# Normalization tiles and projection units in one interleaved pipeline, and a logarithm with an exponential in place of a square root with a reciprocal

## The chip, the cores and the metric

One Trainium2 chip, all eight of its NeuronCores, one program on every core with different data. Each core has a matrix engine (TensorE, in the profile PE, with its weight loads as PEld), a vector engine (VectorE, DVE), an activation engine (ScalarE, ACT), a general engine (GpSimd, POOL), and a queue for data transfers (SyncE, SP); GpSimd issues transfers too. The metric is the device time of the slowest core in microseconds (us).

## The reference

One layer of a bidirectional encoder over two prompts of 4096 positions and four samples of 2048, width 2048. Cut to what the change touches:

```python
def _rmsnorm(x, gain):
    xf = x.astype(jnp.float32)
    y = xf * lax.rsqrt(jnp.mean(xf * xf, axis=-1, keepdims=True) + RMS_EPS) * gain.astype(jnp.float32)
    return y.astype(x.dtype)

def _layer(x, rms_gain, w_in, q_norm_gain, k_norm_gain, w_fourier, w_out):
    B, S, _ = x.shape
    h = _rmsnorm(x, rms_gain)
    proj = jnp.einsum('bsd,de->bse', h, w_in)
    A, F = ATTN_WIDTH, FOURIER_WIDTH
    q, k, v, g_a, u_f, g_f = jnp.split(proj, [A, 2 * A, 3 * A, 4 * A, 4 * A + F], axis=-1)
    q = _partial_rope(_rmsnorm(q.reshape(B, S, N_HEADS, HEAD_DIM), q_norm_gain))
    k = _partial_rope(_rmsnorm(k.reshape(B, S, N_HEADS, HEAD_DIM), k_norm_gain))
    v = v.reshape(B, S, N_HEADS, HEAD_DIM)
    attn = _dilated_attention(q, k, v).reshape(B, S, A)
    attn = attn * jax.nn.silu(g_a.astype(jnp.float32))
    four = _fourier_mix(u_f, w_fourier) * jax.nn.silu(g_f.astype(jnp.float32))
    mix = jnp.concatenate([attn, four], axis=-1).astype(x.dtype)
    return x + jnp.einsum('bse,ed->bsd', mix, w_out)
```

## The kernel before, in words

Each core owns 2048 positions. For keys, values and the Fourier branch it also computes what it needs of positions that it doesn't own: 1024 halo positions and 2048 others, both handed in as `x_ext`. The program runs in stages, with a barrier after each (every engine waits for every semaphore):

1. **Norm of x_ext**, 24 tiles of 128 rows (`phase_norm`). A tile is loaded into one of three buffers `xt` on SP; ACT squares it with a running sum into `ss` and takes the root; DVE takes the reciprocal and multiplies into `xn` (bf16); PE transposes `xn` in 16 pieces of 128x128 into two PSUM buffers `ptb`; ACT copies one half, DVE the other, into `hT` (features on partitions).
2. **Projections of the others** (`phase_proj`, own=False): 12 units of 256 columns of `w_in`, four each of k, v and u, in this order. GpSimd issues the load of a unit's weights three units ahead into `wbf`. A k or v unit is 4 blocks of 16 matmuls of 512 columns; a u unit is 16 items of 16 matmuls of 256 columns. Each block accumulates in one of four PSUM buffers `pacc`.
3. **Norm of x_own**, 16 tiles. 4. **Projections of the own positions**, 24 units: q, k, v, ga, u, gf, with 8 blocks a unit (u: 16 items).
5. Attention, 6. the DFT of the Fourier branch, 7. the output projection. These three are the same in both kernels.

After the matmuls a q or k block goes through: ACT squares into `sq`; PE sums over the head by a matmul with ones into `pss`; ACT takes the root into `rs`; DVE takes the reciprocal of the whole 128x512 tile; DVE scales into `ot`; PE swaps the rope halves by a matmul into `ppq`; GpSimd and DVE form the two rope products (`t1`, `t2`), GpSimd adds them, and SP stores `ot` to KS or QS. A v, ga or gf block is one ACT operation and a store; a u item is one ACT copy into `ub` (others), or two DVE operations (own), with a store for every eight items.

Every engine and queue works in program order. The order comes from `run_pipeline`: an item is a list of stages, and stage s of item b is written out in step b + skew[s]; within a step lower stages come first. Waits are put in by `fw`, which tracks who last wrote and read each buffer. All DMAs but the weight loads are issued on SP, so a load written behind a store is issued only when what is stored is ready.

Of the kernel before, what the change touches and what calls it, by code (L numbers as in the profile page):

```python
# [172 lines left out]
def build(debug=False):  # L173
# [33 lines left out]
    with ExitStack() as st:  # L207
# [74 lines left out]
        def phase_norm(x_src, hT, ntiles):  # L282
            with ExitStack() as s2:
                NXT = 3
                xt = [SB(s2, "xt%d" % i, [128, DM], F32) for i in range(NXT)]
                r_xt = [fw.res() for _ in range(NXT)]
                junk = SB(s2, "junk", [128, DM], BF16)
                r_junk = fw.res()
                xn = [SB(s2, "xn%d" % i, [128, DM], BF16) for i in range(NXT)]
                r_xn = [fw.res() for _ in range(NXT)]  # L290
                gb = SB(s2, "gb", [128, DM], F32)
                r_gb = fw.res()
                ss = [SB(s2, "ss%d" % i, [128, 1], F32) for i in range(NXT)]
                r_ss = [fw.res() for _ in range(NXT)]
# [1 line left out]
                r_ptb = [fw.res() for _ in range(6)]
                ld(gb[:], rms_g.broadcast_to([128, DM]), [r_gb], key="gb")
                items = []
                for t in range(ntiles):
                    sl = t % NXT  # L300

                    def s0(t=t, sl=sl):
                        ld(xt[sl][:], x_src[128 * t:128 * t + 128, :], [r_xt[sl]], key="xt%d" % sl)

                    def s1(t=t, sl=sl):
                        actv(junk[:], xt[sl][:], AF.Square, [r_xt[sl]], [r_junk, r_ss[sl]], accum=ss[sl][:])
                        actv(ss[sl][:], ss[sl][:], AF.Sqrt, [r_ss[sl]], [r_ss[sl]], scale=1.0 / DM, bias=EPS)
                        recip(ss[sl][:], ss[sl][:], [r_ss[sl]], [r_ss[sl]])
                        stt(xn[sl][:], xt[sl][:], ss[sl][:], gb[:], ALU.mult, ALU.mult,
                            [r_xt[sl], r_ss[sl], r_gb], [r_xn[sl]])  # L310

                    def s2_(t=t, sl=sl):
                        for half in range(2):
                            bi = (2 * t + half) % 6
                            for c in range(8):
                                cc = 8 * half + c
                                tr(ptb[bi][:, c, :], xn[sl][:, cc * 128:(cc + 1) * 128], ident[:],
                                   [r_xn[sl], r_const], [r_ptb[bi]], inc=(c == 7))

                    def s3(t=t, sl=sl):  # L320
                        for half in range(2):
                            bi = (2 * t + half) % 6
                            cp(act if half == 0 else dve, hT[:, 8 * half:8 * half + 8, 128 * t:128 * t + 128],
                               ptb[bi][:], [r_ptb[bi]], [])

                    items.append([s0, s1, s2_, s3])
# [639 lines left out]
```

How the kernel before makes its waits and increments, by code:

```python
    def _wait(self, eng, ev):  # L81
        if ev is None:
            return
        if eng.is_pe and ev.sid == eng.sid:
            return
        if eng.seen.get(ev.sid, 0) >= ev.val:
            return
        eng.seen[ev.sid] = ev.val
        sem, val = ev.sem, ev.val
        eng.prog.append(lambda h: h.wait_ge(sem, val))
# [18 lines left out]
    def op(self, eng, fn, reads=(), writes=(), inc=True):  # L109
        self._deps(eng, reads, writes)
        eng.nins += 1
        if inc:
            eng.count += 1
            ev = Ev(eng.sem, eng.count, eng.sid)
            sem = eng.sem
            eng.prog.append(lambda h: fn(h).then_inc(sem, 1))
        else:
            ev = Ev(eng.sem, eng.count + 1, eng.sid)
            eng.prog.append(lambda h: fn(h))
        self._commit(ev, reads, writes)
        return ev
# [1 line left out]
    def dma(self, q, out, in_, reads=(), writes=(), key=None, **kw):  # L123
        self._deps(q, reads, writes)
        if key not in self.dsems:
            self.dsems[key] = self.new_sem("d_" + key)
            self.dcount[key] = 0
        sem = self.dsems[key]
        self.dcount[key] += 16
        ev = Ev(sem, self.dcount[key], self.sid(sem))
        q.nins += 1
        q.prog.append(lambda h: h.dma_start(out=out, in_=in_, **kw).then_inc(sem, 16))
        self._commit(ev, reads, writes)
        return ev
```

## Time and profile before

| | |
|---|---|
| median of 2 runs | 2172.84 us (2171.18 to 2174.49) |
| the profiled execution | 2192.85 us; its span 2191.3 us on core 6, the slowest |
| busy: PE, DVE, ACT, POOL | 84%, 39%, 24%, 13% of the span |
| chain that ended last, by engine | PE 59%, DVE 19%, DMA 9%, issue 6%, ACT 3%, SPq 3% |
| spans of the eight cores | 2151.1 to 2191.3 us, granted clock 0.916 to 0.956 |

The profile is one execution on its slowest core, 20 us over the median. Busy shares are means over stages that have different limits; the chain of waits, followed through time, tells which engine ends each stage. The granted clock is a share of full speed: 1.00 is 2.4 GHz and 0.50 is 1.2 GHz.

### The profile page before, as it was taken

Reading aid. Unit: us, or ns where it says so; the run is one execution under the profiler, and the core shown is the slowest. Engines: PE = TensorE matmul, PEld = TensorE weight load, DVE = VectorE, ACT = ScalarE, POOL = GpSimd, SP = SyncE. Lnnn points to the kernel's source line nnn. Section 1 sums busy time; section 2 is a strip of 40 time slices with the busy share of each in tenths; the row PEclk is TensorE's granted clock in tenths of the full one; section 3 lists DMA queues with packets and bytes.
Section 4 is the critical chain, followed back from the end, with each engine's and each line's share of the span. In section 5 each row is a group of like instructions: output and inputs, shape, how many; then the busy total and the mean of one; then the engine's idle time right before and its main releaser. Section 6 shows DMA issues by size and latency. Waiting matters only on the chain.

```text
span 2191.3 us, 33547 instructions; the slowest of 8 cores (2151.1 to 2191.3 us)
## 1 busy us (share of the span) xinstructions
PE 1830.5 (84%) x12481; PEld 1155.3 (53%) x12568; DVE 857.3 (39%) x888; ACT 518.3 (24%) x923; POOL 275.3 (13%) x217
## 2 busy tenths in 40 slices
PE   1468999258888889999999788878837999999999
PEld 0333488233333334446864477766635787754443
DVE  1769100369999950002420166656601111112211
ACT  2742122352222211110001144554501111100000
POOL 0005200004554530000000000010010000000000
PEclk9569999559999999999999899999968999999988
DMA  9846921972232324445751411211089362158443
GB/s 175 268 131 111 164 58 40 226 196 44 46 67 46 66 61 77 75 77 118 155 112 38 153 67 59 79 68 69 1 143 199 89 162 77 40 89 203 153 130 118
DMA packets 262143, 232.84 MB, mean 106 GB/s; under 512 B 42208, under 2 KB 235872, under 8 KB 254432
## 3 DMA queue, kind: packets, MB, share of 16 engines
q1 hardware_dynamic: 170128, 184.03, 27.9%
q0 software_dynamic: 91856, 46.66, 17.2%
q8 instruction: 103, 1.69, 0.3%
q14 instruction: 56, 0.46, 0.1%
HBM read 218.60 MB, written 58.72 MB: 127 GB/s over the span
## 4 chain that ended last, share of the span: by engine, by line
PE 59%; DVE 19%; DMA 9%; issue 6%; ACT 3%; SPq 3%; DVEq 0%; POOL 0%; ACTq 0%; POOLq 0%
PE ps_pacc L212 28%; DVE sb_rs L240 12%; PE ps_px L212 9%; PE ps_py L212 9%; PE ps_psc L212 6%; SPq L132 3%; DMA sb_xt<-x_own 2%; DMA sb_xt<-x_ext 2%; DVE sb_t L228 2%; PE ps_pnum L212 2%; PE ps_pden L212 2%; DMA sb_xr<-x_own 2%; DVE sb_xn L231 2%; DVE sb_Vd L237 1%; ACT sb_junk L225 1%
## 5 line engine op out<-in xcount | busy, mean ns | idle before, releaser
L212 PE MATMUL ps_pacc<-sb_hT,sb_wbf 128*128 128x512 bf16 x3010 | 677.2, 381 | 11.5 <-DVE sb_ot L231 5.8
L212 PEld LDWEIGHTS ps_pacc<-sb_hT,sb_wbf 128*128 128x128 bf16 x3072 | 301.0, 98 | 358.4 <-issue 9.2
L212 PE MATMUL ps_px<-sb_TB,sb_sdb 128*128 128x256 bf16 x2048 | 236.3, 280 | 48.5 <-DMA sb_sdb<-SDS 43.8
L240 DVE RECIPROCAL sb_rs<-sb_rs 128x512 f32<-128x512 f32 x80 | 267.5, 3343 | 23.3 <-ACT sb_rs L225 23.3
L212 PEld LDWEIGHTS ps_px<-sb_TB,sb_sdb 128*128 128x128 bf16 x2048 | 205.2, 100 | 78.7 <-issue 49.6
L212 PE MATMUL ps_py<-sb_wo,sb_mixT 128*128 128x512 bf16 x1003 | 239.6, 403 | 6.2 <-DVE sb_yo L228 3.9
L212 PE MATMUL ps_pacc<-sb_wbf,sb_hT 128*128 128x256 bf16 x2048 | 223.9, 273 | 0.0
L212 PEld LDWEIGHTS ps_pacc<-sb_wbf,sb_hT 128*128 128x128 bf16 x2048 | 200.4, 98 | 23.6
L215 PE MATMUL ps_ptb<-sb_ident,sb_xn 128*128 128x128 bf16 x640 | 74.6, 309 | 156.8 <-DVE sb_xn L231 78.2
L212 PE MATMUL ps_psc<-sb_qT,sb_kT 128*128 128x128 bf16 (+1 forms) x552 | 171.3, 350 | 23.0 <-ACT sb_PT L225 22.8
L212 PEld LDWEIGHTS ps_py<-sb_wo,sb_mixT 128*128 128x128 bf16 x1024 | 104.6, 102 | 141.0 <-issue 67.4
L225 ACT ACTIVATE sb_PT<-ps_psc 128x384 bf16<-128x384 f32 (+2 forms) x280 | 129.0, 464 | 162.7 <-PE ps_pden L212 120.7
L228 DVE TENSOR_TENSOR sb_ub<-ps_pacc,sb_uo 128x256 bf16<-128x256 f32 x128 | 48.6, 419 | 277.4 <-PE ps_pacc L212 277.3
L215 PEld LDWEIGHTS ps_ptb<-sb_ident,sb_xn 128*128 128x128 bf16 x640 | 65.1, 143 | 166.0 <-issue 166.0
L212 PE MATMUL ps_psc<-sb_mk,sb_ident 128*128 128x128 bf16 (+1 forms) x552 | 138.8, 262 | 0.0
L212 PE MATMUL ps_pnum<-sb_PT,sb_Vd 128*128 128x128 bf16 x768 | 123.5, 227 | 13.3 <-DVE sb_accN L237 13.3
L132 POOL DMA_DIRECT2D sb_wbf<-w_in x36 | 42.2, 1173 | 687.8 <-PE ps_pacc L212 351.3
L212 PE MATMUL ps_pden<-sb_PT,sb_ones 128*128 128x128 bf16 x768 | 123.4, 227 | 0.0
L228 DVE TENSOR_TENSOR sb_yo<-ps_py,sb_xr 128x512 f32<-128x512 f32 x64 | 44.1, 691 | 202.1 <-PE ps_py L212 155.1
L228 POOL TENSOR_TENSOR sb_ot<-sb_t 32x512 bf16<-32x512 f32 x80 | 100.5, 1256 | 177.9 <-DVE sb_t L228 177.4
L237 DVE CAST sb_XS<-ps_px 128x512 bf16<-128x512 f32 x32 | 22.1, 691 | 254.9 <-PE ps_px L212 254.9
L225 ACT ACTIVATE sb_sq<-ps_pacc 128x512 bf16<-128x512 f32 x80 | 47.8, 597 | 301.0 <-PE ps_pacc L212 293.6
(47 smaller groups left out, 1530.5 us busy)
## 6 DMA issues: line engine op xcount, KB each, us to landing
sb_wbf<-w_in POOLq DMA_DIRECT2D x36, 1024.0 KB, 11.1
sb_xt<-x_ext SPq DMA_DIRECT2D x24, 1024.0 KB, 6.7
sb_xt<-x_own SPq DMA_DIRECT2D x16, 1024.0 KB, 10.2
sb_TB<-dft SPq DMA_DIRECT2D x16, 1024.0 KB, 9.5
...
```

Of the source, the lines that this page charges most:

```text
L132: q.prog.append(lambda h: h.dma_start(out=out, in_=in_, **kw).then_inc(sem, 16))
L212: return fw.op(pe, lambda h: h.matmul(out, lhsT=lhsT, rhs=rhs, start=start, stop=stop), R, W, inc)
L215: return fw.op(pe, lambda h: h.transpose(out=out, in_=in_, identity=idn), R, W, inc)
L225: return fw.op(act, lambda h: h.activation(out=out, in_=in_, func=func, **kw), R, W)
L228: return fw.op(eng, lambda h: h.tensor_tensor(out=out, in0=a, in1=b, op=op), R, W)
L231: return fw.op(dve, lambda h: h.scalar_tensor_tensor(out=out, in0=in0, scalar=scalar, in1=in1, op0=op0, op1=op1), R, W)
L237: return fw.op(eng, lambda h: h.tensor_copy(out=out, in_=in_), R, W)
L240: return fw.op(dve, lambda h: h.reciprocal(out=out, in_=in_), R, W)
```

## The change

The norm of the tiles and the projections of the others become one list of items for `run_pipeline`, which now takes a skew for each item. The order of units is u, k, v. Sixteen tiles of the others (`n_oth`) come first, from the fifth on each followed by a u item; then the remaining 52 u items with a halo tile (`n_halo`) after every sixth; then 32 k and v blocks with one own tile (`n_own`) after every second. The halo has a buffer of its own, `hT_h`; the own tiles overwrite `hT_oo` when the u items have read it. The barrier between them goes; one barrier is left ahead of the own projections. PSUM now holds both kinds at once: `pacc` has three buffers (four before), `pss` and `ppq` one each (two), `ptb` three (six), and both halves of a tile use the same one, so the second half's transposes wait for the first half's copy. `xt` has two buffers (three), `sq`, `rs`, `t1`, `t2` two (three). In every q and k block the square root and the reciprocal become ACT's Ln and Exp with scale -0.5. The two rope tables are loaded ahead of the first tile.

```diff
-        def run_pipeline(items, skew):
-            n = len(items)
-            ns = len(skew)
-            for step in range(n + max(skew)):
-                for s in range(ns):
-                    b = step - skew[s]
-                    if 0 <= b < n and s < len(items[b]) and items[b][s] is not None:
-                        items[b][s]()
+        def run_pipeline(items, skew=None):
+            norm = [it if isinstance(it, tuple) else (it, skew) for it in items]
+            n = len(norm)
+            maxs = max(max(sk[:len(st)]) for st, sk in norm)
+            for step in range(n + maxs):
+                for s in range(8):
+                    for b in range(max(0, step - maxs), min(n, step + 1)):
+                        st, sk = norm[b]
+                        if s < len(st) and st[s] is not None and sk[s] == step - b:
+                            st[s]()
...
-                NXT = 3
-                xt = [SB(s2, "xt%d" % i, [128, DM], F32) for i in range(NXT)]
...
-                ptb = [PS(s2, "ptb%d" % i, [128, 8, 128], BF16) for i in range(6)]
...
-                                    actv(rs[p][:], pss[p2][:], AF.Sqrt, [r_pss[p2]], [r_rs[p]], scale=1.0 / 128, bias=EPS)
-                                    recip(rs[p][:], rs[p][:], [r_rs[p]], [r_rs[p]])
-                                    stt(ot[o][:], pacc[a][:], gain[:], rs[p][:], ALU.mult, ALU.mult,
-                                        [r_pacc[a], r_rs[p], r_const], [r_ot[o]])
...
-                run_pipeline(items, [0, 0, 1, 1, 2, 2])
-                fw.barrier()
+        NSKEW = [0, 1, 2, 3, 4]
+        PSKEW = [0, 0, 1, 1, 2, 2]
...
-            units_o = [("k", i, 1024 + 256 * i) for i in range(4)] + \
-                      [("v", i, 2048 + 256 * i) for i in range(4)] + \
-                      [("u", i, 4096 + 256 * i) for i in range(4)]
-            prefetch_units(units_o, wbfA, r_wbfA)
-            phase_norm(x_ext, hT, 24)
-            phase_proj(hT, units_o, rope_oth, False, wbfA, r_wbfA)
...
+            hT_oo = SB(sA, "hT_oo", [128, 16, NT], BF16)
+            hT_h = SB(sA, "hT_h", [128, 16, 1024], BF16)
+            r_hToo = [fw.res() for _ in range(16)]
+            r_hTh = [fw.res() for _ in range(8)]
...
+            pacc = [PS(sA, "pacc%d" % i, [128, 512], F32) for i in range(3)]
+            pss = [PS(sA, "pss%d" % i, [128, 512], F32) for i in range(1)]
+            ppq = [PS(sA, "ppq%d" % i, [128, 512], F32) for i in range(1)]
+            ptb = [PS(sA, "ptb%d" % i, [128, 8, 128], BF16) for i in range(3)]
...
+            units_e = [("u", i, 4096 + 256 * i) for i in range(4)] + \
+                      [("k", i, 1024 + 256 * i) for i in range(4)] + \
+                      [("v", i, 2048 + 256 * i) for i in range(4)]
...
+                    def s0(sl=sl, rows=rows):
+                        ld(xt[sl][:], x_src[rows, :], [r_xt[sl]], key="xt%d" % sl)
+                    def s1(sl=sl, sn=sn):
+                        actv(junk[:], xt[sl][:], AF.Square, [r_xt[sl]], [r_junk, r_ss[sl]], accum=ss[sl][:])
+                        actv(ss[sl][:], ss[sl][:], AF.Sqrt, [r_ss[sl]], [r_ss[sl]], scale=1.0 / DM, bias=EPS)
+                        recip(ss[sl][:], ss[sl][:], [r_ss[sl]], [r_ss[sl]])
+                        stt(xn[sn][:], xt[sl][:], ss[sl][:], gb[:], ALU.mult, ALU.mult,
+                            [r_xt[sl], r_ss[sl], r_gb], [r_xn[sn]])
+                    def trh(half, sn=sn, bi=bi):
+                        for c in range(8):
+                            cc = 8 * half + c
+                            tr(ptb[bi][:, c, :], xn[sn][:, cc * 128:(cc + 1) * 128], ident[:],
+                               [r_xn[sn], r_const], [r_ptb[bi]], inc=(c == 7))
+                    def evh(half, t=t, bi=bi):
+                        cp(act if half == 0 else dve, hT_buf[:, 8 * half:8 * half + 8, 128 * t:128 * t + 128],
+                           ptb[bi][:], [r_ptb[bi]], [r_hT[t]])
+                    def s2_(trh=trh):
+                        trh(0)
+                    def s3(trh=trh, evh=evh):
+                        evh(0)
+                        trh(1)
+                    def s4(evh=evh):
+                        evh(1)
+                    out.append(([s0, s1, s2_, s3, s4], NSKEW))
...
+                                mm(pacc[a][:], wbf[sl][:, c, 128 * sub:128 * sub + 128],
+                                   hsrc[:, c, 512 * b:512 * b + 512],
+                                   c == 0, c == 15, [r_wbf[sl]] + rtiles, [r_pacc[a]], inc=(c == 15))
...
+                                actv(rs[p][:], pss[0][:], AF.Ln, [r_pss[0]], [r_rs[p]], scale=1.0 / 128, bias=EPS)
+                                actv(rs[p][:], rs[p][:], AF.Exp, [r_rs[p]], [r_rs[p]], scale=-0.5)
+                                stt(ot[o][:], pacc[a][:], gain[:], rs[p][:], ALU.mult, ALU.mult,
+                                    [r_pacc[a], r_rs[p], r_const], [r_ot[o]])
...
+                            out.append(([s0, s1, s2_, s3, s4, s5], PSKEW))
...
+                NS, NO = 2, 5
...
+                NXT = 2
+                A1["xt"] = [SB(sX, "xt%d" % i, [128, DM], F32) for i in range(NXT)]
...
+                n_oth = norm_items(x_ext, 1024, 16, hT_oo, r_hToo, A1)
+                n_halo = norm_items(x_ext, 0, 8, hT_h, r_hTh, A1)
+                n_own = norm_items(x_own, 0, 16, hT_oo, r_hToo, A1)
+                u_items = []
+                for g in range(0, 4):
+                    u_items += unit_items(g, PE_)
+                kv_items = []
+                for g in range(4, 12):
+                    kv_items += unit_items(g, PE_)
+                items = []
+                ui = 0
+                for t in range(16):
+                    items.append(n_oth[t])
+                    if t >= 4:
+                        items.append(u_items[ui])
+                        ui += 1
+                hi = 0
+                while ui < len(u_items):
+                    items.append(u_items[ui])
+                    ui += 1
+                    if ui % 6 == 0 and hi < 8:
+                        items.append(n_halo[hi])
+                        hi += 1
+                while hi < 8:
+                    items.append(n_halo[hi])
+                    hi += 1
+                oi = 0
+                for j, it in enumerate(kv_items):
+                    items.append(it)
+                    if j % 2 == 1 and oi < 16:
+                        items.append(n_own[oi])
+                        oi += 1
+                while oi < 16:
+                    items.append(n_own[oi])
+                    oi += 1
+                run_pipeline(items)
+                for g in range(12, 12 + NW - 1):
+                    load_unit(g)
+                fw.barrier()
...
+                PO_ = post_bufs(sY, rope_own, NT, True)
+                items = []
+                for g in range(12, len(all_units)):
+                    items += unit_items(g, PO_)
+                run_pipeline(items)
+                fw.barrier()
```

On **SP**, where the k blocks of the others are, before: the loads of the tiles stand together ahead of all stores (these are the last of `x_ext`, and the first stores of k).

```order
L132 DMA sb11_xt0<-x_ext 128x2048
L132 DMA sb12_xt1<-x_ext 128x2048
L132 DMA sb13_xt2<-x_ext 128x2048
L132 DMA sb28_cosT<-rope_oth 32x2048
L132 DMA sb29_sinT<-rope_oth 32x2048
L132 DMA KS<-sb36_ot0 128x512 x2
L132 DMA KS<-sb37_ot1 128x512 x2
L132 DMA KS<-sb38_ot2 128x512 x2
```

On **SP** at the same blocks, now: own tiles' loads alternate with the stores of two blocks.

```order
L132 DMA sb20_xt0<-x_own 128x2048
L132 DMA KS<-sb35_ot0 128x512 x2
L132 DMA KS<-sb36_ot1 128x512 x2
L132 DMA sb21_xt1<-x_own 128x2048
L132 DMA KS<-sb37_ot2 128x512 x2
L132 DMA KS<-sb38_ot3 128x512 x2
L132 DMA sb20_xt0<-x_own 128x2048
```

What moved: each load of an own tile now stands behind the four stores of a pair of k blocks.

On **DVE** in the k blocks, before: reciprocal, scaling, rope product, over and over.

```order
L240 RECIPROCAL sb33_rs0<-sb33_rs0 128x512
L231 SCALAR_TENSOR_TENSOR sb39_ot3<-ps54_pacc3,sb5_kg_t,sb33_rs0 128x512
L228 TENSOR_TENSOR sb46_t2_2<-ps57_ppq0,sb29_sinT 32x512
L240 RECIPROCAL sb34_rs1<-sb34_rs1 128x512
L231 SCALAR_TENSOR_TENSOR sb40_ot4<-ps51_pacc0,sb5_kg_t,sb34_rs1 128x512
```

On **DVE** there now, for two blocks and one own tile (`ss1`, `xn1` and the copy to `hT_oo` are the tiles').

```order
L228 TENSOR_TENSOR sb42_t2_0<-ps16_ppq0,sb30_sinT 32x512
L240 RECIPROCAL sb26_ss1<-sb26_ss1 128x1
L231 SCALAR_TENSOR_TENSOR sb23_xn1<-sb21_xt1,sb26_ss1,sb28_gb 128x2048
L237 COPY sb6_hT_oo<-ps17_ptb0 128x8x128
L228 TENSOR_TENSOR sb43_t2_1<-ps16_ppq0,sb30_sinT 32x512
L231 SCALAR_TENSOR_TENSOR sb39_ot4<-ps14_pacc2,sb5_kg_t,sb33_rs0 128x512
L231 SCALAR_TENSOR_TENSOR sb35_ot0<-ps12_pacc0,sb5_kg_t,sb34_rs1 128x512
```

What moved: the wide reciprocal is gone, and the second block's rope product `t2_1` stands behind the tile's normalization.

On **PE** among the u items, before: blocks of 16 matmuls and nothing else.

```order
L212 MATMUL ps51_pacc0<-sb8_wbf1,sb6_hT 128x256 x16
L212 MATMUL ps52_pacc1<-sb8_wbf1,sb6_hT 128x256 x16
L212 MATMUL ps53_pacc2<-sb8_wbf1,sb6_hT 128x256 x16
L212 MATMUL ps54_pacc3<-sb8_wbf1,sb6_hT 128x256 x16
L212 MATMUL ps51_pacc0<-sb8_wbf1,sb6_hT 128x256 x16
```

On **PE** there now, around one halo tile (`ptb1` holds its transposes).

```order
L212 MATMUL ps13_pacc1<-sb9_wbf1,sb6_hT_oo 128x256 x16
L215 MATMUL ps19_ptb2<-sb1_ident,sb24_xn2 128x128 x8
L212 MATMUL ps14_pacc2<-sb9_wbf1,sb6_hT_oo 128x256 x16
L215 MATMUL ps19_ptb2<-sb1_ident,sb24_xn2 128x128 x8
L212 MATMUL ps12_pacc0<-sb9_wbf1,sb6_hT_oo 128x256 x16
```

What moved: the 16 transposes of a tile come in two halves with one u item between them; the first half stands behind the second u item after the tile's place in the list.

## Rows read from the trace of the kernel before

**Rows 1.** Windows by stage: stretch and length, engines' busy us (instructions), granted clock, DMA share, GB/s.
```profile
27.00:140.00 113.00, 44.77 (x384) 39.20 (x386) 74.12 (x72) 75.53 (x97) 0.00 (x0) 0.63 0.75 235
140.00:276.00 136.00, 122.01 (x539) 53.21 (x549) 74.27 (x48) 26.51 (x48) 47.52 (x40) 0.98 0.73 126
...
388.00:481.00 93.00, 29.83 (x256) 26.17 (x258) 49.56 (x48) 49.49 (x64) 3.43 (x3) 0.51 0.88 232
481.00:792.00 311.00, 261.68 (x1141) 110.33 (x1164) 289.21 (x186) 69.05 (x127) 155.76 (x131) 0.99 0.30 55
```

**Rows 2.** Chain of waits in time, own q and k: start us, length us, what.
```profile
481.20 9.29 PE ps_pacc L212 x31
491.76 3.36 DVE sb_rs L240
...
793.74 3.36 DVE sb_rs L240
```

**Rows 3.** Timeline of ACT, blocks of 512 columns without a wait on PE's side.
```profile
912.71 0.60 ACT L225 ACTIVATE sb_ot<-ps_pacc 128x512 bf16<-128x512 f32 x1 [2.86 <-PE ps_pacc L212]
916.16 0.60 ACT L225 ACTIVATE sb_ot<-ps_pacc 128x512 bf16<-128x512 f32 x1 [2.86 <-PE ps_pacc L212]
```

**Rows 4.** Timeline of ACT, u items of the others.
```profile
301.86 0.37 ACT L236 CAST sb_ub<-ps_pacc 128x256 bf16<-128x256 f32 x1 [1.37 <-PE ps_pacc L212]
303.61 0.37 ACT L236 CAST sb_ub<-ps_pacc 128x256 bf16<-128x256 f32 x1 [1.38 <-PE ps_pacc L212]
```

**Rows 5.** Groups by line: count, busy us, mean ns of one, idle before it.
```profile
L225 ACT ACTIVATE sb_sq<-ps_pacc 128x512 bf16<-128x512 f32 x80 | 47.8, 597 | 301.0 <-PE ps_pacc L212 293.6 <-remote 7.4
L225 ACT ACTIVATE sb_rs<-ps_pss 128x512 f32<-128x512 f32 x80 | 47.3, 592 | 0.0
L231 DVE SCALAR_TENSOR_TENSOR sb_ot<-ps_pacc,sb_qg_t,sb_rs 128x512 bf16<-128x512 f32 x32 | 24.0, 750 | 5.2 <-DVE sb_rs L240 4.7
L228 DVE TENSOR_TENSOR sb_t<-ps_ppq,sb_sinT 32x512 f32<-32x512 f32 x80 | 53.5, 669 | 0.2
L228 POOL TENSOR_TENSOR sb_ot<-sb_t 32x512 bf16<-32x512 f32 x80 | 100.5, 1256 | 177.9 <-DVE sb_t L228 177.4 <-POOL sb_t L228 0.5
L236 ACT COPY sb_hT<-ps_ptb 128x1024 bf16<-128x1024 bf16 x40 | 39.8, 997 | 4.6 <-PE ps_ptb L215 4.6
L237 DVE COPY sb_hT<-ps_ptb 128x1024 bf16<-128x1024 bf16 x40 | 27.2, 683 | 2.1 <-PE ps_ptb L215 2.1
L225 ACT ACTIVATE sb_accD<-sb_accD 128x2048 f32<-128x2048 f32 x16 | 30.6, 1915 | 3.3 <-DVE sb_accD L228 2.6
L225 ACT ACT_TABLE_LOAD x3 | 3.8, 1283 | 59.9 <-DMA sb_xt<-x_ext 39.0 <-PE ps_psc L212 18.0 <-PE ps_pacc L212 2.9
```

**Rows 6.** Timeline of one tile of the norm of x_ext, from the square on.
```profile
99.56 1.91 ACT L225 ACTIVATE sb_junk<-sb_xt 128x2048 bf16<-128x2048 f32 x1
...
101.65 0.20 ACT L225 ACTIVATE sb_ss<-sb_ss 128x1 f32<-128x1 f32 x1
...
102.22 2.35 DVE L231 SCALAR_TENSOR_TENSOR sb_xn<-sb_xt,sb_ss,sb_gb 128x2048 bf16<-128x2048 f32 x1
...
104.83 1.86 PE L215 MATMUL ps_ptb<-sb_ident,sb_xn 128*128 128x128 bf16 x16 [1.34 <-DVE sb_xn L231]
```

**Rows 7.** Loads: issues by line (KB each, us to landing).
```profile
sb_xt<-x_ext SPq DMA_DIRECT2D x24, 1024.0 KB, 6.7
sb_xt<-x_own SPq DMA_DIRECT2D x16, 1024.0 KB, 10.2
```

**Rows 8.** Chain of waits in time: the first load of a tile and the last.
```profile
27.26 11.71 DMA sb_xt<-x_ext
...
467.83 4.71 DMA sb_xt<-x_own
```

**Rows 9.** Windows as in rows 1: the norm of x_ext once running, the last stretch.
```profile
56.00:140.00 84.00, 39.17 (x336) 34.32 (x338) 63.95 (x64) 63.62 (x82) 0.00 (x0) 0.50 0.72 233
...
2089.00:2187.00 98.00, 97.29 (x367) 40.57 (x373) 15.90 (x23) 0.00 (x0) 0.00 (x0) 0.81 0.39 125
```

More of the change, by code:

```diff
@@ L279, in ldw @@
         def ldw(out, in_, W=(), key=None):
             return fw.dma(pool, out, in_, (), W, key=key)
-        def phase_norm(x_src, hT, ntiles):
-            with ExitStack() as s2:
-                NXT = 3
-                xt = [SB(s2, "xt%d" % i, [128, DM], F32) for i in range(NXT)]
[L286 to L294, printed above, removed]
-                ptb = [PS(s2, "ptb%d" % i, [128, 8, 128], BF16) for i in range(6)]
[L296 to L326, printed above, removed]
-                run_pipeline(items, [0, 1, 2, 3])
-                fw.barrier()
@@ L517, in build, with load_unit @@
                       [("gf", i, 5120 + 256 * i) for i in range(4)]
-            prefetch_units(units_w, wbfA, r_wbfA)
-            phase_norm(x_own, hT, 16)
-            phase_proj(hT, units_w, rope_own, True, wbfA, r_wbfA)
+            all_units = [(k, i, c, False) for (k, i, c) in units_e] + [(k, i, c, True) for (k, i, c) in units_w]
+            cnt = {"acc": 0, "pp": 0, "ot": 0, "nt": 0, "ptb": 0}
+            def load_unit(g):
+                kind, idx, col0, own = all_units[g]
+                sl = g % NW
+                ldw(wbf[sl][:], w_in[:, col0:col0 + 256].rearrange("(c p) n -> p c n", p=128),
+                    [r_wbf[sl]], key="wbf%d" % sl)
@@ new lines, in build, with norm_items @@
+            for g in range(NW - 1):
+                load_unit(g)
+            def norm_items(x_src, row0, ntiles, hT_buf, r_hT, A1):
+                xt, r_xt, xn, r_xn, ss, r_ss = A1["xt"], A1["r_xt"], A1["xn"], A1["r_xn"], A1["ss"], A1["r_ss"]
+                junk, r_junk, gb, r_gb = A1["junk"], A1["r_junk"], A1["gb"], A1["r_gb"]
+                NXT = len(xt)
+                out = []
+                for t in range(ntiles):
+                    sl = cnt["nt"] % NXT
+                    sn = cnt["nt"] % len(xn)
+                    cnt["nt"] += 1
+                    bi = cnt["ptb"] % NPTB
+                    cnt["ptb"] += 1
+                    rows = slice(row0 + 128 * t, row0 + 128 * t + 128)
+                    def s0(sl=sl, rows=rows):
[22 more added lines that the diff above has]
+                    out.append(([s0, s1, s2_, s3, s4], NSKEW))
+                return out
@@ L522, in build @@
+            with ExitStack() as sY:
+                PO_ = post_bufs(sY, rope_own, NT, True)
[4 more added lines that the diff above has]
+                fw.barrier()
         with ExitStack() as sM:
```

304 lines of the change are left out of this document (152 added, 152 removed).

## The prediction

> **What bounds the kernel now.** I read the chain of waits in time first, then the windows by stage, then single blocks and tiles. Up to the attention the chain has three kinds of stretch. In the two norm stages it runs through tile loads and DVE: PE is busy 45 of 113 us and 30 of 93 us, at a clock of 0.63 and 0.51 [rows 1]. In the own q and k blocks it hops from one wide reciprocal to the next, 64 of them from 491.76 to 793.74, 4.79 us apart [rows 2], with PE busy 262 of 311 us [rows 1]. All else is PE at full pace: 3.45 us a block of 16 matmuls of 512 columns [rows 3], 1.75 us a u item [rows 4]. So before the attention some 230 us pass without projections, and a q or k block has 0.9 us of slack in PE. Attention, DFT and output projection are untouched; the own v, ga, u and gf units were PE-bound and stay so.
>
> **The own q and k blocks.** The reciprocal goes. ACT gets an Exp of the size of its root, 0.59 [rows 5], and then has 0.60 + 2 x 0.59 = 1.78 us a block; DVE keeps 0.75 + 0.67 = 1.42. PE needs 3.45 and two single matmuls at 3.45/16 = 0.22, so 3.88. With one `pss` and one `ppq` the chain behind a block's matmuls must fit: square done at 0.7, Ln 1.3, Exp 1.9, scaling 2.8, rope product 3.5, and `ppq` is written anew at 4.1. It fits by 0.6, so PE sets the pace: 64 x (4.79 - 3.88) = **58 us won**. The bounds are 64 (PE paying nothing for the single matmuls' buffers) and 30 (0.45 us of new waits a block).
>
> **The fused stretch.** Its end is the start of the own projections, 481 us before [rows 2]. Three parts.
>
> (a) Sixteen tiles of the others. Their first load landed at 39.0 before [rows 8]; two rope tables now stand ahead of it, the second waiting for the first, so I start the first square at 43. From a square to the normalized tile is 5.0 us, to the transposes 5.25 [rows 6]. With two `xt` buffers in place of three, two tiles cost 5.0 + 0.35 + the load's landing. A load took 4.7 alone [rows 8] and 6.7 in the median of the norm of x_ext [rows 7], so 5.0 to 6.0 us a tile; I take 5.7. 43 + 15 x 5.7 + 5 + 3.5 (the 13th tile's load stands on SP behind the store of the eighth u item) = **137**; ends 126 and 142. Twelve u items hide in it.
>
> (b) 51 u items, 89 us, and eight halo tiles. Say the item before a tile ends at E. ACT copies it (0.37), squares, DVE normalizes: transposes from E + 5.8, but PE has only two items to do, to E + 3.5, and idles 2.3. The first half takes 0.93 [rows 6]. The second half uses the same `ptb` and waits until ACT has copied the next item and then the first half (0.37 + 1.00 [rows 5] and hops): 1.65 idle, then 0.93. So 5.8 us a tile, 46 for eight. Loads come late on top: SP issues a tile's load behind the last store of u, one for every eight items. Two of the eight tiles stand right behind a store (8 us late each), two have a lead of two items (2.4 each): 21. With 3.5 for the last tile of (a): 89 + 3.5 + 46 + 21 = **160**; from 139 (no load late) to 180 (loads of 10.2 us, the median of the norm of x_own, where weights were loaded too [rows 7]).
>
> (c) 32 k and v blocks with 16 own tiles. In the k part a loop closes that the profile of before doesn't have. On SP the next tile's load stands behind the stores of a pair; the second store waits for GpSimd's sum, that for the rope product on DVE, and that stands on DVE behind this tile's normalization, which waits for this tile's load. So **no load starts before the tile ahead of it is normalized**, though there are two buffers. The loop: 0.2 to start, 5.0, a table load of 1.28 (below), DVE's copy 0.68, product 0.67, sum 1.26 [rows 5], hops 0.4, two issues 0.7, and the landing. I take 5.5 for that, near the lone load, since weights are in flight a third of the time: 15.7 us a pair, between 14.9 and 20.4. PE's own round with its waits for ACT is shorter: 6.9 for two blocks, 1.86 transposes, 0.66 single matmuls, and 1.28 + 0.59 + 0.59 + 1.00 + 0.4 for Ln, Exp and copy: 13.3. A first square 10.8 us after the last u item and seven loops make 121. In the v part a store waits for ACT alone, so a load starts 1.5 us after a pair's matmuls: 6.9 + 1.86 + 1.2 for the half's copy + 1.4 for the tile = 11.4, seven times, plus 5.3 to get there: 85. The last tile comes after all blocks with nothing beside it: 1.5 + 5.5 + 5.25 + two halves with copies 4.0 + 0.5 = 17. **223** in all, from 205 to 275.
>
> Tables: the trace has three loads of 1.28 us in all, and the attention's end alternates Ln with Exp (x16) without one [rows 5]. So own q and k blocks should need none, but in the k part a tile's root stands between the logarithms, hence two a pair, one of them in the loop. The Trainium skill (ScalarE: Activation LUTs, section "Table sets: the hidden batching unit") has this as a rule against such mixing: batch activations by set; and Ln and Exp share a set, which the trace agrees with. Its section "What ACT_TABLE_LOAD costs" adds a drain of about 1.38 us to a switch, which no row here shows; by it seven loops would add 10 us and the sum below would be 2164.
>
> **The sum.** 137 + 160 + 223 = 520, 39 us later than 481. The barrier ahead of it costs before what it costs after, and the first weights are loaded by then. 39 - 58 = -19 against the profiled execution's 2192.85: 2174. That execution is 20 us over the median of 2172.84, as its last stretch ran at 0.81 of the clock [rows 9]; I carry the difference over: **2154**, a ratio of 0.991. Two per cent is 43 us, about what a measurement of this kernel can tell from no change. So: no change, within 2%. Its own range, from the ends above taken half together, is 2130 to 2200.
>
> **The rivals.**
>
> 1. *The queue doesn't bind: loads come in time.* For it: 1 MB alone lands in 4.7 us, and GpSimd and DVE have time to spare. Against: the order on SP and DVE is fixed. Then (b) is 139, k pairs take 13.3 and v pairs 10.1, the end 12: 10.8 + 93 + 5.3 + 71 + 12 = 192, and 137 + 139 + 192 = 468; -13 - 58: 2102.
>
> 2. *It overlaps as drawn*, PE waiting for nothing after (a): 137 + 89 + 32 x 3.45 + 16 x 0.22 x 2 + 25 tiles x 1.8 = 388, and 12 for the last tile: 400; -81 - 58: 2034. The waits of (b) speak against it; they follow from one `ptb` for both halves and one step between load and square.
>
> 3. *Slower: TensorE stays at its lower level in the fused stretch.* In the norm of x_ext, busy 39 of 84 us, it was granted 0.50, 1.2 GHz, throughout [rows 9]; in the k part by my sum PE works 9.4 of 15.7 us with 8 us of near idleness between pairs. At 1.2 GHz a block takes 6.9 us and a u item 3.5: (a) some 14 us more, (b) 45 (the waits there are covered then), k pairs 20.8 and v pairs 17.3, so 36 and 41. Throughout, that is 136 and 2290. It turns to slower by 2% (2216) when 46% of the stretch runs at 1.2 GHz. Against: between u items and v blocks PE is busy three quarters of the time, and in the own q and k stage, busy 84%, the clock was 0.99 [rows 1].
>
> 4. *The clock of 0.81 in own q and k.* The last stretch had it with PE busy 97 of 98 us [rows 9]; q and k blocks become as dense. 64 x 3.88/0.81 = 307, what the reciprocal cost: 58 lost, 2212.
>
> 5. *Ln and Exp don't stay in one table here*, the change of root then doing little of what it says: two loads a block, ACT 1.78 + 2.57 = 4.35, 64 x 0.47 = 30: 2184.
>
> **How the numbers follow.** Forecast 0.57, rivals 0.18, 0.06, 0.10, 0.05, 0.04. Faster by over 2%: the second rival, most of the first, and 0.05 of the forecast's lower end, 0.26. Slower by over 2%: most of the third and some of the fourth, 0.10. Within: 0.64. The range reaches down to the first rival and up to the fourth, 2100 to 2212, and leaves out the second and most of the third.
>
> **What would show it.** Right: own projections' first matmul near 520; on SP, waits of tile loads for GpSimd's sums in the k part, squares there some 15.7 us apart; q and k blocks 3.9 apart with no RECIPROCAL of `rs`; about 17 more table loads. Wrong: squares in the k part 13 us apart or less (first rival), u items 3.5 us apart (third), table loads in the hundred (fifth). What I trust least is the landing time of a load among weights and stores: 1 us of it is 7 us in k, 4 in v, 8 in (a) and 4 in (b).

## The result, and the profile after

The changed kernel took 2199.57 us (median of 11 runs), the kernel before 2175.68 (10 runs beside them): a ratio of 1.011, interval 1.009 to 1.013. It is slower, by 24 us, where the prediction had 19 us faster. The time lies within the 2% that the forecast called no change, but on the other side of the kernel before. Runs in which one die was slowed are left out of the ratios.

The profiled execution took 2190.78 us, its slowest core a span of 2189.3. Its groups of matmuls, with the first and last start in us, give the two edges of the change: k blocks of the others begin at 316.7, the own projections at 563.2.

```profile
L212 PE MATMUL ps_pacc<-sb_hT_oo,sb_wbf x2560: 377/379/635, 563.2 to 1258.6; 128*128 128x512 bf16 x197
L212 PE MATMUL ps_pacc<-sb_hT_h,sb_wbf x512: 378/379/635, 316.7 to 545.8; 128*128 128x512 bf16 x171
```

The own projections began at 481.2 before [rows 2], so the fused stretch is 82 us longer, where 39 was forecast. From their first matmul to their last it is 695 us now; before, with the last one at 1234.6, it was 753: the 58 us that were forecast. 82 - 58 = 24, all of the result. (The two profiled executions differ by 2 us only, because the one before lost 26 us more behind its own projections, in stages that are the same in both kernels: its output projection had a granted clock of 0.91, the one of now 1.00.)

The windows by stage (columns as in rows 1; own q and k is the sixth row) show the fused stretch in its three parts: the tiles of the others to 159, u items and halo tiles to 317, and k blocks to 444 and v blocks to 566 with the own tiles:

```profile
0.00:43.00 43.00, 0.00 (x0) 0.00 (x0) 0.00 (x0) 0.00 (x0) 4.91 (x8) 1.00 0.97 127
43.00:159.00 116.00, 59.75 (x564) 48.60 (x565) 50.48 (x48) 56.94 (x83) 1.15 (x1) 0.94 0.47 159
159.00:317.00 158.00, 105.76 (x849) 85.88 (x847) 25.65 (x24) 40.48 (x78) 2.28 (x2) 0.81 0.36 88
317.00:444.00 127.00, 93.93 (x429) 41.77 (x428) 42.63 (x53) 73.02 (x97) 42.96 (x36) 0.84 0.60 137
444.00:566.00 122.00, 74.14 (x379) 36.03 (x378) 28.83 (x28) 34.78 (x48) 5.89 (x5) 0.79 0.63 140
566.00:824.00 258.00, 257.28 (x1186) 116.20 (x1185) 85.63 (x128) 112.39 (x195) 160.28 (x135) 0.99 0.37 68
824.00:1259.00 435.00, 434.96 (x2522) 246.46 (x2520) 48.34 (x128) 56.44 (x94) 15.57 (x14) 1.00 0.45 89
```

PE was busy 262 of 311 us in own q and k [rows 1] and is now busy 257 of 258. In the fused stretch it is busy 106 of 158, 94 of 127 and 74 of 122 us, at clocks of 0.81, 0.84 and 0.79. In the chain of waits a block of own q and k now begins every 3.88 us, where it was 4.79 [rows 2]:

```profile
601.34 3.45 PE ps_pacc L212 x16
605.22 3.45 PE ps_pacc L212 x16
609.11 3.45 PE ps_pacc L212 x16
```

One halo tile, in time order over the engines. PE waits 8.8 us for a tile whose load came late, the u item behind it takes 3.37 us in place of 1.75 [rows 4], then the second half waits 1.58 us for ACT's copy of the first:

```profile
190.51 2.35 DVE L231 SCALAR_TENSOR_TENSOR sb_xn<-sb_xt,sb_ss,sb_gb 128x2048 bf16<-128x2048 f32 x1
...
193.01 1.01 PE L215 MATMUL ps_ptb<-sb_ident,sb_xn 128*128 128x128 bf16 x8 [8.83 <-DVE sb_xn L231]
...
193.82 3.37 PE L212 MATMUL ps_pacc<-sb_wbf,sb_hT_oo 128*128 128x256 bf16 x16
197.34 0.37 ACT L236 CAST sb_ub<-ps_pacc 128x256 bf16<-128x256 f32 x1 [6.43 <-PE ps_pacc L212]
197.60 1.02 ACT L236 COPY sb_hT_h<-ps_ptb 128x1024 bf16<-128x1024 bf16 x1
...
198.77 0.61 PE L215 MATMUL ps_ptb<-sb_ident,sb_xn 128*128 128x128 bf16 x8 [1.58 <-ACT sb_hT_h L236]
```

The waits of PE from 160 to 318 (total, times, longest) are over all eight:

```profile
PE ps_ptb L215 <- DVE sb_xn L231: 39.6, 8, 10.4
PE ps_ptb L215 <- ACT sb_hT_h L236: 12.6, 8, 1.6
```

In the k part SP waits for GpSimd's sums before it can store and then load (waits of SP from 159 to 560, columns as above):

```profile
SPq L90 <- POOL sb_ot L228: 107.0, 16, 13.0
```

In the v part the timelines of SP, ACT and PE, read together, show a loop. SP issues a load at 450.72; ACT's square waits for it until 458.68; behind the square stand the copies of two v blocks, whose matmuls PE had ended at 455.55; only then can SP issue their four stores, and behind these, at 463.95, the next load.

```profile
450.72 0.34 SPq L132 DMA_DIRECT2D sb_xt<-x_own  x1
461.95 1.84 SPq L132 DMA_DIRECT2D VS<-sb_ot  x4
463.95 0.34 SPq L132 DMA_DIRECT2D sb_xt<-x_own  x1
```

```profile
448.48 7.07 PE L212 MATMUL ps_pacc<-sb_hT_h,sb_wbf 128*128 128x512 bf16 x32
...
458.68 1.91 ACT L225 ACTIVATE sb_junk<-sb_xt 128x2048 bf16<-128x2048 f32 x1 [10.79 <-DMA sb_xt<-x_own]
...
460.97 1.07 ACT L236 CAST sb_ot<-ps_pacc 128x512 bf16<-128x512 f32 x2
```

### The profile page after: what moved, and what is told of

It is laid out like the page before. It is cut to its first block, busy times and chain, and to the rows that moved or that the text cites. A ratio compares the mean times of both kernels' runs of the same rounds, so it can differ in the third digit from the quotient of the medians.

```text
span 2189.3 us, 33575 instructions; the slowest of 8 cores (2167.2 to 2189.3 us)
## 1 busy us (share of the span) xinstructions
PE 1830.5 (84%) x12568; PEld 1149.3 (52%) x12568; DVE 596.1 (27%) x808; ACT 589.2 (27%) x1020; POOL 275.7 (13%) x217
## 4 chain that ended last, share of the span: by engine, by line
PE 70%; DMA 10%; ACT 6%; DVE 6%; issue 4%; SPq 3%; POOL 1%; DVEq 0%; ACTq 0%; POOLq 0%
PE ps_pacc L212 36%; PE ps_py L212 10%; PE ps_px L212 9%; PE ps_psc L212 6%; DMA sb_xt<-x_own 3%; SPq L132 3%; DMA sb_xt<-x_ext 3%; ACT sb_junk L225 2%; DVE sb_xn L231 2%; PE ps_pnum L212 2%; PE ps_pden L212 2%; DVE sb_Vd L237 1%; PE ps_ptb L215 1%; DMA sb_TB<-dft 1%; PE ps_pf L212 1%
## 5 line engine op out<-in xcount | busy, mean ns | idle before, releaser
L212 PE MATMUL ps_pacc<-sb_hT_oo,sb_wbf 128*128 128x512 bf16 x2560 | 566.2, 380 | 1.1 <-DVE sb_hT_oo L237 1.1
L212 PEld LDWEIGHTS ps_pacc<-sb_hT_oo,sb_wbf 128*128 128x128 bf16 x2560 | 251.1, 98 | 304.6 <-issue 4.9
L212 PE MATMUL ps_pacc<-sb_wbf,sb_hT_oo 128*128 128x256 bf16 x2048 | 248.4, 286 | 1.5 <-DVE sb_hT_oo L237 1.5
L212 PEld LDWEIGHTS ps_pacc<-sb_wbf,sb_hT_oo 128*128 128x128 bf16 x2048 | 208.5, 102 | 33.6 <-issue 1.7
L212 PE MATMUL ps_py<-sb_wo,sb_mixT 128*128 128x512 bf16 x1024 | 221.2, 379 | 0.8 <-DVE sb_mixT L228 0.8
L215 PEld LDWEIGHTS ps_ptb<-sb_ident,sb_xn 128*128 128x128 bf16 x640 | 46.6, 112 | 231.6 <-issue 230.5
L212 PE MATMUL ps_pacc<-sb_hT_h,sb_wbf 128*128 128x512 bf16 x512 | 134.9, 427 | 0.0
L225 ACT ACTIVATE sb_ot<-ps_pacc 128x512 bf16<-128x512 f32 x64 | 38.2, 597 | 290.5 <-PE ps_pacc L212 290.5
L225 ACT ACTIVATE sb_junk<-sb_xt 128x2048 bf16<-128x2048 f32 x40 | 76.4, 1911 | 124.8 <-DMA sb_xt<-x_own 77.3
L212 PEld LDWEIGHTS ps_pnum<-sb_PT,sb_Vd 128*128 128x128 bf16 x768 | 81.5, 106 | 36.0 <-issue 14.7
```

Of the source, the lines that this page charges most:

```text
L212: return fw.op(pe, lambda h: h.matmul(out, lhsT=lhsT, rhs=rhs, start=start, stop=stop), R, W, inc)
L215: return fw.op(pe, lambda h: h.transpose(out=out, in_=in_, identity=idn), R, W, inc)
L225: return fw.op(act, lambda h: h.activation(out=out, in_=in_, func=func, **kw), R, W)
```

## The experiments

Ratios are to the kernel before, with the 95% interval; "less" and "more" against the changed kernel go by the difference of ratios times 2176 us.

### The two parts of the change by themselves

In q and k blocks of the kernel before:

```diff
-actv(rs[p][:], pss[p2][:], AF.Sqrt, ..., scale=1.0 / 128, bias=EPS)
-recip(rs[p][:], rs[p][:], ...)
+actv(rs[p][:], pss[p2][:], AF.Ln, ..., scale=1.0 / 128, bias=EPS)
+actv(rs[p][:], rs[p][:], AF.Exp, ..., scale=-0.5)
```

> The kernel before with Ln and Exp in place of Sqrt and the wide reciprocal in every q and k block, nothing fused. If the own q and k term of the prediction is right by itself, 64 own blocks go from 4.79 to about 3.9 us (58) and the 16 k blocks of the others with them (15): about 2176 - 73 = 2103. If the gain belongs to the fused program only (the buffers, the table loads), the time stays within 10 us of 2176.

Measured: 2107.73 us, ratio 0.967 (0.965 to 0.969), 71 us less than before. The term stands by itself, 80 blocks at 0.9 us.

The reverse in the changed kernel, the root and the reciprocal back:

> The changed kernel with Sqrt and the wide reciprocal back in the q and k blocks: the fusion alone. If the two parts of the change add up, own q and k blocks are 4.8 us or more again (58 to 64 more; one pss and one ppq may make it more), and the k loop of the fused stretch lengthens by the difference between Ln, Exp, table load and root, reciprocal (about 1 us, 7 times): 2200 + 65 = 2265. If the parts interact, it is off this by 20 or more.

Measured: ratio 1.049 (1.048 to 1.051), 84 more than the changed kernel. The fused stretch is 11 us longer (own projections from 574.0), but own q and k cost more than 65: the chain of waits goes round in 10.1 us for two blocks, 5.1 a block.

```profile
604.07 3.36 DVE sb_rs L240
608.19 0.68 DVE sb_t L228
609.38 3.47 PE ps_pacc L212 x16
614.18 3.37 DVE sb_rs L240
```

That is 0.3 a block more than the 4.79 of [rows 2], 19 us over 64, about what the sum is off: with fewer buffers the reciprocal costs more than before. From 600 to 800 PE waits 39 times, 41 us in all, for the rope product of DVE that reads the one `ppq`; before, it waited there for the scaled block. That points at `ppq`, but no run gives back this buffer alone. So the fusion alone costs 4.9%, and Ln and Exp give back 71 (before) or 84 us (fused).

### Loads moved ahead

```diff
-n_halo = norm_items(x_ext, 0, 8, hT_h, r_hTh, A1)
-n_own = norm_items(x_own, 0, 16, hT_oo, r_hToo, A1)
+n_halo = norm_items(x_ext, 0, 8, hT_h, r_hTh, A1, [0, 6, 7, 8, 9])
+n_own = norm_items(x_own, 0, 16, hT_oo, r_hToo, A1, [0, 4, 5, 6, 7])
```

The numbers are the steps at which load, square, first transposes, second and last copy stand, in place of 0 to 4; a halo tile's place is moved up five u items, an own tile's one pair.

> The changed kernel with the loads of halo and own tiles moved ahead on SP (5 items ahead of now for halo tiles, one pair of blocks ahead for own tiles); squares, transposes and copies stay where they are. Theory A, the missed 46 us are late loads (issued behind stores, and landing in 7 us rather than 5.5): halo tiles all 17 us apart (30 less), k pairs 13.3 us (18 less), v pairs about 10 (30 less), tail 7 less: about 2200 - 85 = 2115. Theory B, TensorE at 1.2 GHz after each wait for a normalized tile: the waits of 2 to 3 us for the norm chain stay, so does the clock near 0.8, k pairs 14.5 to 16 and v pairs 12 to 13: 2150 to 2175.

Measured: 2144.16 us, ratio 0.983 (0.982 to 0.985), 60 less. k pairs (two blocks with their own tile) went to 14.0 us, v pairs to 10.0, but halo tiles came 20.5 us apart: the new places put a step without a u item between square and transposes. PE then had one item to cover the chain and waited 3.8 us a tile, at a granted clock of 0.77. With the old places kept (steps 0, 8, 9, 10, 11, and a whole period's move):

> The early loads again, with the halo tiles' squares and transposes at exactly the places that they have in the changed kernel (in the first try a tile's transposes stood behind one u item instead of two, and the halo tiles came 20.5 us apart). Theory: the missing u item cost 1.75 us of idle and as much again by the clock after it, so halo tiles come 17.0 us apart, 28 less: 2144 - 28 = 2116. If the loads' traffic made the 20.5, nothing changes and it stays at 2140 to 2145.

Measured: ratio 0.973 (0.966 to 0.980), 83 less than the changed kernel; halo tiles 17.02 apart in the profile, k blocks of the others from 283.8, own projections from 485.3, 78 earlier than in the changed kernel; the granted clock among the halo tiles is 0.91. One u item of cover is worth 3.5 us a tile. The other end, no loads:

```diff
-ld(xt[sl][:], x_src[rows, :], [r_xt[sl]], key="xt%d" % sl)
+if first:
+    ld(xt[sl][:], x_src[rows, :], [r_xt[sl]], key="xt%d" % sl)
```

> The changed kernel with the loads of all tiles but the first two left out (every later tile normalizes one of those two again), so loads cost neither order nor landing nor bandwidth. Theory A: as the early loads or 20 to 30 us better, since (a) too goes down from 5.4 to about 5 us a tile and stores and weights have the queues alone: 2085 to 2105. Theory B: the transposes' waits and the clock stay: about 2140 to 2165.

Measured: 2104.21 us, ratio 0.965 (0.964 to 0.967), 99 less. Halo tiles 17.02 apart, k pairs 14.1, v pairs 9.2, tiles of the others 4.4. What loads cost the fused stretch is thus some 100 us, of which moving them ahead gets back four fifths. The windows of k and v, first without loads, then with early ones (the DMA share is the last but one):

```profile
283.00:390.00 107.00, 81.40 (x414) 38.80 (x413) 43.63 (x51) 67.98 (x90) 47.14 (x34) 0.88 0.43 73
390.00:456.00 66.00, 54.07 (x329) 27.39 (x327) 22.64 (x23) 29.33 (x42) 3.48 (x3) 0.99 0.67 121
```

```profile
299.00:385.00 86.00, 65.22 (x321) 30.60 (x320) 34.89 (x43) 54.66 (x72) 38.59 (x28) 0.87 0.70 153
385.00:478.00 93.00, 73.36 (x423) 36.04 (x421) 30.92 (x31) 43.41 (x60) 12.62 (x9) 0.96 0.92 193
```

k pairs are PE's own round with its waits for ACT now, the same with and without loads; v pairs keep the DMA engines busy 0.92 of the time, and the loads land in 12.2 us there.

### The clock

Idle transposes ahead of the waiting ones, loads and order as in the changed kernel:

```diff
 def trh(half, sn=sn, bi=bi):
+    bn = (bi + 1) % NPTB
+    for c in range(fill[half]):      # (28, 20) for halo and own tiles
+        tr(ptb[bn][:, c % 8, :], ident[:], ident[:], ...)
```

> The changed kernel with 28 idle transposes of the identity ahead of a halo or own tile's first half and 20 ahead of its second (48 x 0.076 = 3.6 us, what TensorE idles there when the load is in time), so that TensorE works while it waits; loads and order are those of the changed kernel. Theory B, most of the missed 46 us are blocks at 1.2 GHz after the waits: about 2160. Theory A, the lower clock is hidden behind the loops through the loads in k and v and costs only in the halo part, 1.7 us a tile, 14 in all: 2183 to 2190.

Measured: 2190.80 us, ratio 1.007 (1.002 to 1.011), 9 less, which the intervals don't tell from none. The profile tells more. Timeline of PE there:

```profile
194.25 1.01 PE L215 MATMUL ps_ptb<-sb_ident,sb_xn 128*128 128x128 bf16 x8 [8.19 <-DVE sb_xn L231]
195.05 2.88 PE L212 MATMUL ps_pacc<-sb_wbf,sb_hT_oo 128*128 128x256 bf16 x16
...
210.94 0.61 PE L215 MATMUL ps_ptb<-sb_ident,sb_xn 128*128 128x128 bf16 x8 [0.52 <-DVE sb_xn L231]
211.38 1.91 PE L212 MATMUL ps_pacc<-sb_wbf,sb_hT_oo 128*128 128x256 bf16 x16
```

Where the idle transposes cover the wait (second pair of rows, a wait of 0.52 left) the u item takes 1.9 us, and such tiles come 15.4 us apart in place of 17.0: the clock costs 1.7 us a halo tile. Where the load is late they don't, and the item is slow again, 2.9. From the first halo tile to the last 134 us passed, 8 less than in the changed kernel. In k and v nothing was won (they took 250 us, 246 in the changed kernel), though the granted clock rose from 0.84 and 0.79 to 0.93 and 0.92. In v the waits are long enough to hold the idle transposes, so the clock doesn't bound that loop. In k they are not: 28 idle transposes take 1.7 us, PE waited 1.5 at most for a tile there, and pairs came 16.6 us apart in place of 15.9, so that a gain of less than a microsecond a pair may be hidden; no run tells.

### The waits of the transposes

Early loads as above, and (the edit in short):

```diff
-bi = cnt["ptb"] % NPTB
+bi = [cnt["ptb"] % NPTB, (cnt["ptb"] + 1) % NPTB]   # one ptb a half, halo and own tiles
...
-[0, 8, 9, 10, 11] / [0, 4, 5, 6, 7]
+[0, 8, 10, 11, 12] / [0, 4, 6, 7, 8]
```

> Early loads as above, and besides the two halves of a halo or own tile have a ptb buffer each and are transposed one item later, so that neither half should wait for DVE or ACT. Theory: the waits (2.1 and 1.6 us a halo tile) go and with them the u item at 1.2 GHz (1.7 more than at 2.4): halo tiles about 11.7 us apart, 42 less; k pairs 12 (ACT's work and DMA then bind; 14.0 before, of which 2 by pss waiting for ACT stay), v pairs stay at 12.2, bound by the DMA engines: 2116 - 42 - 16 = 2058. If TensorE is held at 1.2 GHz for another reason than these waits, u items stay at 3.4 us and the time at 2085 to 2100.

Measured: 2077.20 us, ratio 0.951 (0.946 to 0.957). Halo tiles came 11.87 us apart, and PE was busy 82 of 84 us there at full clock:

```profile
159.00:243.00 84.00, 81.61 (x795) 72.31 (x793) 23.01 (x23) 36.45 (x72) 2.28 (x2) 1.00 0.65 152
```

The 47 us against the kernel with early loads agree with the 42 for the halo tiles. k pairs stayed at 13.9: the waits that bind there are those for `pss` and `ppq`, 14.6 and 8.7 us for seven pairs, so that half of the expectation failed.

### The v part: order or landing

```diff
-out.append(([s0, s1, s2_, s3, s4], NSKEW))
+out.append(([s0, s1, s2_, s3, s4], NSKEW if t < late else [0, 3, 4, 5, 6]))   # late = 8, own tiles
```

> The changed kernel with one edit in the v part alone: the squares, transposes and copies of the last eight own tiles come one pair of blocks later (two blocks' copies then stand ahead of a tile's square on ACT, not behind it), their loads stay where they are. Theory A1, the missed 26 us of (c) are an order: in the v part the stores stand behind ACT's copies, these behind the square of the tile, and that behind its load, so that no load starts before the load ahead of it has landed; then v pairs go from 14.1 to about 10, as with early loads, and the time to about 2170. Theory A2, they are the landing time (7.4 us in place of 5.5): nothing goes, 2195 to 2200.

Measured: ratio 0.998 (0.996 to 1.000), 27 less. Over four cores v pairs took 11.1 to 11.7 us on average, against 13.5 to 14.1 in the changed kernel, and 10.8 once running; its loads landed in 7.9. The time agrees with A1; of the 27, the profile shows 14 from the first k block to the own projections, as its k pairs were slower by half a microsecond. The square no longer waits for a load, the copies stand ahead of it, and SP issues a load every 10.8 us (rows of ACT, then of SP):

```profile
495.86 0.59 ACT L236 CAST sb_ot<-ps_pacc 128x512 bf16<-128x512 f32 x1 [4.33 <-PE ps_pacc L212]
496.34 1.02 ACT L236 COPY sb_hT_oo<-ps_ptb 128x1024 bf16<-128x1024 bf16 x1
497.25 1.92 ACT L225 ACTIVATE sb_junk<-sb_xt 128x2048 bf16<-128x2048 f32 x1
...
497.46 0.39 SPq L132 DMA_DIRECT2D sb_xt<-x_own  x1
508.23 0.34 SPq L132 DMA_DIRECT2D sb_xt<-x_own  x1
```

The edit also moves the tile's transposes on PE one pair later; that the copies on ACT were what held the stores is read from the rows of the changed kernel, where they ran 5 us after PE had ended.

```diff
 def load_unit(g):
+    if 11 <= g <= 14:
+        return
```

> The changed kernel with the weights of units 11 to 14 not loaded (those units multiply by older weights), which are the weight loads that run in the v part; order as in the changed kernel. Tells the landing time's share: without the weights beside it a load should land in 5.0 to 5.5 us, not 7.4. Theory A1 (order): only the landing's difference goes, 2 us a pair, 8 pairs: 16 less, about 2183, v pairs at 12. Theory A2 (landing): v pairs at 11.4 or below, as forecast, and 22 to 26 less: 2175.

Measured: ratio 1.003 (1.002 to 1.005), 17 less; v pairs 12.5 to 13.0 over four cores. Loads in the v part landed in 5.5 us, against 7.4 in the changed kernel (issues by line, KB each, median us to landing; first without those weights, then the changed kernel):

```profile
sb_xt<-x_own SPq DMA_DIRECT2D x8, 1024.0 KB, 5.5
```

```profile
sb_xt<-x_own SPq DMA_DIRECT2D x8, 1024.0 KB, 7.4
```

So with the landing that the prediction assumed, pairs still took over a microsecond more than its 11.4, and with the order changed and the landing at 7.9, less. The order puts the landing into the loop.

### The table loads

```diff
-actv(ss[sl][:], ss[sl][:], AF.Sqrt, ..., scale=1.0 / DM, bias=EPS)
-recip(ss[sl][:], ss[sl][:], ...)
+actv(ss[sl][:], ss[sl][:], AF.Ln, ..., scale=1.0 / DM, bias=EPS)
+actv(ss[sl][:], ss[sl][:], AF.Exp, ..., scale=-0.5)
```

> The changed kernel with the root of a tile's sum by Ln and Exp too (128x1), so that no Sqrt is left and no table is loaded between the k blocks. One load of 1.28 us and DVE's small reciprocal are in the k loop, an Exp of 0.2 comes in: 1.2 us a pair less, 15.9 to 14.7, 7 loops: 2190. If the PE round (14.0 without loads) binds first, the whole is there too; if table loads were covered, nothing changes.

Measured: 2198.52 us, ratio 1.009 (1.007 to 1.010): no change that can be told, as if they were covered. They weren't: no table load is left in k, but pairs took 15.4 to 15.7 us over four cores (15.8 to 16.4 in the changed kernel), while loads landed in 6.4 to 7.0 us there where they had taken 5.3 to 6.6. The later landing is about what is missing of the 1.2 us a pair that were expected. The v pairs lengthened too, to 14.2 to 15.2. Why the loads land later is open.

### Another start, and all together

Early loads without the transposes' waits, with the constants' loads no longer waiting for each other, the first tile's load right behind them, one unit of weights at once in place of three, and the rope tables and other units behind later tiles:

```diff
-ld(ident[:], ident_d, [r_const], key="c0")
+ld(ident[:], ident_d, (), key="c0")
...
+after_load(n_oth[6], lambda: load_unit(1))
+after_load(n_oth[9], lambda: PE_["rope"]())
```

> The kernel without transposes' waits, and besides another order at the start: the constants' loads don't wait for each other, the first tile's load comes right behind the identity's, then gains, the second tile; one unit of weights at once instead of three, rope tables and the other units behind later tiles. The first tile was normalized at 53 us before; its load should land at 10 to 15 now, so 30 to 35 less than the kernel without transposes' waits: about 2025. If the weights of the first unit are late (they took 28 us among the others), 10 of it is lost.

Measured: 2060.23 us, ratio 0.944 (0.936 to 0.951), 17 less than without it (2057 to 2070 us against 2068 to 2079, run beside each other), half of what was expected. The first tile's normalization began at 22.89 in place of 52.44, but the 16th's at 126.3 in place of 139.7: the first tiles' loads took 12 to 15 us each beside the weights.

With the tile's root by Ln and Exp, and the first weights behind the third tile's load:

> The kernel with early loads, no transposes' waits and the other start, and besides the tile's root by Ln and Exp, and the first unit's weights behind the third tile's load. k pairs were 13.9 us apart with ACT's two table loads in them (2.57) and PE waiting for it; now about 11.7, where the traffic of 2.5 MB a pair at some 210 GB/s binds: 16 less. The start, where the first two tiles landed after 15 and 13 us beside the weights, 10 less: about 2035. If k pairs stay at 13 or more, something else than the tables holds ACT or pss.

Measured: 2051.28 us, ratio 0.941 (0.939 to 0.942), 6% less than before and the fastest of all, but 16 over the 2035 that was expected. k pairs came 11.4 us apart, as expected, with the DMA share at 0.83; v pairs keep the DMA engines busy for 0.95:

```profile
246.00:336.00 90.00, 76.24 (x410) 36.48 (x409) 43.56 (x45) 50.33 (x83) 52.57 (x35) 0.94 0.83 180
336.00:408.00 72.00, 58.02 (x330) 28.83 (x328) 20.99 (x15) 31.34 (x50) 3.48 (x3) 0.88 0.95 211
```

In the profiles the k and v blocks took 180 us in place of 199; by the ratios only 6 us of that are left, which the wide interval of the kernel before it doesn't settle. The start didn't move: the chain of waits still begins with one load after the other.

```profile
3.43 14.49 DMA sb_xt<-x_ext
22.05 2.36 DVE sb_xn L231
24.48 11.89 DMA sb_xt<-x_ext
```

## Why the prediction was wrong, step by step

The gain of 58 came as forecast. What failed is the other term of the sum, the 39 us by which the fused stretch should end later: it ends 82 later.

**Right: the own q and k blocks.** 58 us forecast, 58 found, in blocks of 3.88 us, and 71 in the kernel before, where the others' 16 k blocks count too. The tables behaved as said: two loads a k pair and one at the first own block, 17 more in all, and none in the other blocks of own q and k. Of the drain that the Trainium skill (ScalarE: Activation LUTs, section "What ACT_TABLE_LOAD costs") adds to a switch the trace shows nothing: the load starts 0.08 us after the instruction ahead of it, and the next one starts when the 1.28 us are over.

```profile
394.81 0.18 ACT L225 ACTIVATION_READ_ACCUMULATOR sb_junk<-sb_xt 128x1 f32 x1
395.07 1.28 ACT L225 ACT_TABLE_LOAD   x1
396.36 0.20 ACT L225 ACTIVATE sb_ss<-sb_ss 128x1 f32<-128x1 f32 x1
```

**Right in kind: the fused stretch costs more than it hides.** Its end was forecast at 520 and came at 563.2, 43 us of the 46 that the time is off. By parts:

- (a) The last tile was normalized at 142.8, not 137: 6. The first was at 55.7, 8 later than forecast, as the first load was issued only when the first rope table had landed, at 42; tiles came 5.4 apart, 0.3 faster than forecast; the 13th, behind a store, cost 13 us and not 9.
- (b) It ended at 316.7, 174 us long and not 160: 14. On-time tiles came 17.0 apart where 16.3 were forecast: the sum takes a u item at 1.75 behind every wait and has no term for the clock's 1.7, and some of its other terms were too high. The rest is late loads, 30 in all, not 21, as the early loads took 30 us off this part. They hit four tiles, as forecast, and PE's waits for them were about as forecast: 7 to 10 us in place of 2.1 for three and 5 for one, 23 over. Most of the other 7 are items behind these waits that ran slower: behind two of them, the last five u items of a period took 9.9 and 10.1, and 8.9 elsewhere. So the late loads were right in number and wait; what the sum left out is TensorE's lower clock after a wait, whose price the idle transposes showed.
- (c) 246.5 us long and not 223: 23. In the k part the loop was as described: pairs of 15.9 us, 15.7 forecast. In the v part it failed: from the last k tile to the last v tile they came 14.1 us apart on average, 11.4 forecast, over 20 us in eight. The wrong step is this one: "In the v part a store waits for ACT alone, so a load starts 1.5 us after a pair's matmuls". ACT's copies stand behind the tile's square in ACT's order, and the square waits for the tile's load; in the rows above the next load starts 8.4 us after the pair's matmuls, not 1.5. So the rule that the prediction had stated for k, that no load starts before the tile ahead of it has come, holds for v as well. Taking the tile's work behind the copies shortened the pairs to 10.8 once running; a short landing alone left them at 12.5 to 13.0.

**The rivals.** The first (loads in time) is what the kernel with early loads runs: 2102 was its forecast, 2116 by its ratio; v pairs met 10.1, k pairs not 13.3 but 14.1. The second (no waits) needed the edits of the transposes, the root and the start too, and came to 2047 by its ratio, not 2034, with the DMA engines busy 0.83 in k and 0.95 in v. The third (1.2 GHz) came in part, and was cheap in time: 1.7 us a halo tile, nothing in v and nothing that shows in k, where the loops through the loads are longer than PE's round. Its forecast of 20.8 us a pair assumed that PE sets the pace. The fourth didn't come: own q and k ran at 0.99. The fifth didn't either.

Left open: why a tile's load lands a microsecond later when the table loads are gone, and how much of the 24 us is run-to-run shifts of late loads in (b): the first k block, its end, began between 309 and 323 in the profiles of kernels that don't touch it.
